# A decoder layer with an expert gather: row sums two groups later, rings of 2 and 3, finer steps of gates and queries

### What is the reference?

```python
y = mg[:, :, 0] * (o_nsa @ w_nsa_out) + mg[:, :, 1] * (o_gmlp @ w_gmlp_out)   # mg = sigmoid(merge_raw)
h = h + y @ w_mix_out
h = h + memory_cross_attention(rms_norm(h, g_xattn), rms_norm(mem, g_mem), w_xq, w_xkv, w_xo)
h = h + peer_ffn(rms_norm(h, g_peer), ...)
return rms_norm(h, g_final)

# peer_ffn, for a chunk of tokens: xc, the picked experts ec, their softmax gates gs
u = peer_u[ec]
a = gelu(jnp.einsum('btd,bted->bte', xc, u))
return jnp.einsum('bte,bted->btd', gs * a, peer_v[ec])
```

### What does the change do?

Row sums and weights of a tile 0 group come two groups behind its dots (`LAG0`), not one; U0 has two slots, V0 three, in the same 40 KB. A head's picks and its softmax gates are two steps, the second one group later (`topk_gate`, `soft`). A merge gate item is split into its two products (`mg` with a fourth field). The first two query products of tiles 1 to 3 are computed on two tiles ahead of the last tile's transposes (`xqa`) and on the third after them. The x tiles are loaded again once 12 of 16 `y` items are done, not 16, and ahead of the `mix` panels. At the end VectorE adds the last group's rows before the sum from PSUM, and ScalarE does a Sqrt ahead of the last norm.

```diff
-UG0, VG0 = 3, 2
+UG0, VG0 = 2, 3
+LAG0 = 2
@@ memory_part
+    if n > 1:
+        out = out[:-1] + [("xqa", ch, 0), ("xqa", ch, 1)] + out[-1:]
@@ first_part (second_part and the costs likewise)
-    out += spread(attention(0), spread([("mg", 0, c) for c in range(KD)], fill, cost), cost)
+    out += spread(attention(0), spread([("mg", 0, c, g) for c in range(KD) for g in range(2)], fill, cost), cost)
@@ buffers
-        U0 = [at(f"U0_{g}", [P, GE0, D], A + 8 * ((g - 1) % UG0)) for g in range(UG0)]
-        V0 = at("V0", [P, VG0, GE0, D], A + 24)
+        U0 = [at(f"U0_{g}", [P, GE0, D], A + 8 * g) for g in range(UG0)]
+        V0 = at("V0", [P, VG0, GE0, D], A + 16)
@@ sync
-                if name == ("xq", 1, 0):
-                    sp.wait_ge(y_ready, 2 * KD)
+                if name == ("mix", 1, 0):
+                    sp.wait_ge(y_ready, KD + 4)
                     for t in range(1, NT):
                         tile(t)
+                if name == ("xq", 1, 0):
+                    sp.wait_ge(y_ready, 2 * KD)
                     gain(2)
                     gain(3)
@@ gpsimd, second group of U for tile 1
-                        pool.wait_ge(dots0_done, (ALL0 - 2) * GE0)
+                        pool.wait_ge(dots0_done, (ALL0 - 1) * GE0)
@@ tensor
+            def query_part(ch, c, lo, hi):
+                name = ("xq", ch, c)
+                if lo == 0:
+                    begin(name)
+                dst = bank[:, bank_of[name][0], lo:hi]
+                ...
+                for k in range(KD):
+                    mm = pe.matmul(dst, w[:, k, c % 2 * P:(c % 2 + 1) * P], hnX[ch][:, k, lo:hi],
+                                   start=(k == 0), stop=(k == KD - 1))
+                if lo:
+                    filled(mm, name)
...
-                    all_turned(norm_no("x", t0 + n - 1) + 1)
-                    cols(it, i, lambda k: hnX[ch][:, k, :], w)
+                    all_turned(norm_no("x", t0 + n - 1) + (key == "xq"))
+                    if ch and i < 2:
+                        query_part(ch, i, *((0, w - P) if key == "xqa" else (w - P, w)))
+                    else:
+                        cols(it, i, lambda k: hnX[ch][:, k, :], w)
@@ scalar
+                if hd + 1 < PH and k == TOPK_AT + 1:
+                    soft(hd + 1)
                 beside(BESIDE[G][0])
...
                     next_head0(hd + 1)
-                    soft(hd + 1)
...
-                if k == TOPK_IN and b + 1 < NB:
+                if k == TOPK_IN + 1 and b + 1 < NB:
                     soft(PICKS0 + b + 1)
...
+            act.activation(pst[:, 3:4], eps_col[:], ACT.Sqrt)
             final_rms(NT - 1)
@@ vector
+            def topk_gate(q, slot):
                 dve.wait_ge(soft_exp, q + 1)
                 peer.link(dve.reciprocal(pst[:, 2:3], pst[:, 1:2]))
                 dve.tensor_scalar(gate[:, slot, :], ex[:], pst[:, 2:3], None, ALU.mult).then_inc(gate_ready, 1)
...
-            for G in range(ALL0 + 1):
+            for G in range(ALL0 + LAG0):
                 hd, k = divmod(G, NG0)
-                if G:
-                    weigh0(G - 1)
+                if G >= LAG0:
+                    dve.wait_ge(gate_ready, (G - LAG0) // NG0 + 1)
+                    weigh0(G - LAG0)
                 for j in range(GE0):
...
-                        if j == 0:
-                            beside(BESIDE[G][0])
-                    if G:
-                        add_row0(G - 1, j)
+                        beside(BESIDE[G][2 * j])
+                    if G >= LAG0:
+                        add_row0(G - LAG0, j)
...
                 if hd + 1 < PH and k == TOPK_AT:
                     topk0(hd + 1)
+                if hd + 1 < PH and k == TOPK_AT + 1:
+                    gate0(hd + 1)
...
-            link.link(add_out1(N1 - 1))
             g = NGRP - 1
...
             for j in range(GE):
                 e = (NG - 1) * GE + j
-                ins = dve.scalar_tensor_tensor(out=h[:, N1, :], in0=V1[g % VG][:, j, :],
-                                               scalar=wgt[:, e:e + 1], in1=h[:, N1, :], op0=ALU.mult, op1=ALU.add)
-                if j < GE - 1:
-                    link.link(ins)
-            ins.then_inc(out1_added, 1)
+                link.link(dve.scalar_tensor_tensor(out=h[:, N1, :], in0=V1[g % VG][:, j, :], scalar=wgt[:, e:e + 1],
+                                                   in1=h[:, N1, :], op0=ALU.mult, op1=ALU.add))
+            add_out1(N1 - 1).then_inc(out1_added, 1)
             final_norm(NT - 1)
```

More of the change, by code:

```diff
@@ L152, in results @@
     if k == "mg":
-        return [("m0", ch, i), ("m1", ch, i)]
+        return [(f"m{it[3]}", ch, i)]
     if k == "y":
@@ L162, in results @@
         return out + ([("xpt", ch, i - 2)] if 2 <= i < XH * n + 2 else [])
-    return [] if k == "vn" else [it]
+    if k == "xqa":
+        return [("xq", ch, i)]
+    return [] if k == "vn" or k == "xq" and ch and i < 2 else [it]
 def panels_of(it):
     k, ch, i = it[0], it[1], it[2] if len(it) > 2 else 0
-    if k in ("q", "kvc", "u", "xq"):
-        return [(k, ch, i // 2)]
+    if k in ("q", "kvc", "u", "xq", "xqa"):
+        return [(k[:2] if k == "xqa" else k, ch, i // 2)]
     if k in ("ks", "kw"):
@@ L219, in first_part @@
 def first_part():
-    cost = {"spatial": 2, "c": 4, "xk": 4, "xv": 7, "att": 3, "mg": 4, "norm": 3}
+    cost = {"spatial": 2, "c": 4, "xk": 4, "xv": 7, "att": 3, "mg": 2, "norm": 3}
     mem = norms("mem")
@@ L238, in second_part @@
     at = out.index(("c", 1, 0))
-    cost = {"att": 2, "ot": 1, "c": 5, "ks": 5, "kw": 5, "vsw": 4, "mg": 10}
-    out = out[:at] + spread(out[at:] + att, [("mg", 1, c) for c in range(EARLY_GATES)], cost)
+    cost = {"att": 2, "ot": 1, "c": 5, "ks": 5, "kw": 5, "vsw": 4, "mg": 5}
+    out = out[:at] + spread(out[at:] + att, [("mg", 1, c, g) for c in range(EARLY_GATES) for g in range(2)], cost)
     return out + [("ot", 1, NT - 1)] + [("y", 1, c) for c in range(KD)] + memory_part(1)
@@ L250, in interleaved @@
     cost = {"q": 5.2, "kvc": 6, "ks": 5.2, "kw": 5.2, "vsw": 4, "gates": 5.3, "v": 8, "vn": 5, "hid": 8, "u": 5.2,
-            "cmp": 2, "spatial": 3, "c": 5, "att": 2.4, "ot": 2, "mg": 10.5, "y": 6, "mix": 7.5, "norm": 3.5, "xq": 5.2,
+            "cmp": 2, "spatial": 3, "c": 5, "att": 2.4, "ot": 2, "mg": 5.2, "y": 6, "mix": 7.5, "norm": 3.5, "xqa": 3.5, "xq": 5.2,
             "xa": 2.6, "xo": 7.5, "q1": 5.2, "s1": 1.5, "t1": 12}
@@ L274, in panel_turns @@
             for p in panels_of(it):
-                used[p] = ("xo", 0, 1, 0) if it[0] == "xop" else results(it)[-1]
+                used[p] = ("xo", 0, 1, 0) if it[0] == "xop" else it if it[0] == "xq" else results(it)[-1]
     names = list(used)
@@ L638, in _ @@
                     sp.wait_ge(og_ready, NT)
+                if name == ("mix", 1, 0):
+                    sp.wait_ge(y_ready, KD + 4)
+                    for t in range(1, NT):
+                        tile(t)
                 if name == ("xq", 1, 0):
                     sp.wait_ge(y_ready, 2 * KD)
-                    for t in range(1, NT):
-                        tile(t)
                     gain(2)
@@ L830, in cols @@
                 product(name or it, lambda k: w[:, k, c % 2 * P:(c % 2 + 1) * P], act, KD, width)
+            def query_part(ch, c, lo, hi):
[3 more added lines that the diff above has]
+                dst = bank[:, bank_of[name][0], lo:hi]
+                pan = panels_of(name)[0]
+                has_panel(pe, pan)
+                w = panel(pan, KD, 256)
+                for k in range(KD):
[3 more added lines that the diff above has]
+                    filled(mm, name)
             def hidden(ch, i):
@@ L997, in item @@
                         wp = panel(name, KD, 256)
-                        for g in range(2):
+                        for g in (it[3:] or range(2)):
                             product((f"m{g}", ch, i), lambda k: wp[:, k, g * P:(g + 1) * P], hn, KD, w)
@@ L1011, in item @@
                     rows(it, lambda k: yT[ch][:, k, it[3] * P:(it[3] + 1) * P])
-                elif key == "xq":
-                    all_turned(norm_no("x", t0 + n - 1) + 1)
-                    cols(it, i, lambda k: hnX[ch][:, k, :], w)
+                elif key in ("xq", "xqa"):
+                    all_turned(norm_no("x", t0 + n - 1) + (key == "xq"))
[3 more added lines that the diff above has]
+                        cols(it, i, lambda k: hnX[ch][:, k, :], w)
                 elif key == "xa":
@@ L1657, in topk0, with gate0, gate1 @@
                 topk(hd, N1 + hd % 2, lambda p: bank[:, SCORES0, p * KEYS:(p + 1) * KEYS], scores0_done, hd + 1, hd - 1)
+            def gate0(hd):
+                topk_gate(hd, N1 + hd % 2)
+            def gate1(b):
+                topk_gate(PICKS0 + b, b % N1)
             def topk1(b):
@@ L1692, in beside @@
                         topk1(it[1])
+                        gate1(it[1])
                     elif it[0] not in ("q1", "s1"):
@@ L1696, in _ @@
             topk0(0)
```

(20 more changed lines are left out.)

### What does the profiler show before the change?

How to read it: one execution, slowest core, us unless ns; L and a number is a source line. 1 busy time by engine, 2 the same in 40 slices (tenths; PEclk the granted TensorE clock), 3 DMA queues, 4 the chain that set the end, 5 groups by cost and what they waited for, 6 DMA issues and landing times.

```text
span 2042.2 us, 18934 instructions
## 1 busy us (share of the span) xinstructions
PE 1713.9 (84%) x6032; PEld 1038.7 (51%) x6032; DVE 1228.6 (60%) x3103; ACT 554.5 (27%) x1245; POOL 1027.5 (50%) x1072
## 2 busy tenths in 40 slices
PE   7999988989889999687769899877777778777776
PEld 7988867766565657455434444333333333333322
DVE  1123137496775765755876666667666766676664
ACT  2262211043554312330312222222222222222221
POOL 0000023444332334432577777577777777777773
PEclk9799999789696999898879999999999989888998
DMA  9445558877564668765699999999999999999995
GB/s 382 164 158 214 182 193 317 309 272 287 199 232 145 213 243 330 266 214 190 229 362 420 420 420 420 417 415 418 418 420 420 420 419 416 419 419 420 420 419 227
DMA packets 165842, 656.89 MB, mean 322 GB/s; under 512 B 18672, under 2 KB 18928, under 8 KB 152944
## 3 DMA queue, kind: packets, MB, share of 16 engines
q0 software_dynamic: 147456, 536.94, 67.5%
q1 hardware_dynamic: 17136, 109.31, 13.8%
q10 hardware_dynamic: 1152, 9.44, 1.2%
HBM read 653.51 MB, written 2.10 MB: 321 GB/s over the span
## 4 chain that ended last, share of the span: by engine, by line
DMA 14%; POOL 12%; PE 11%; DVE 8%; issue 5%; ACT 1%; DVEq 0%; ACTq 0%; SPq 0%; POOLq 0%
PE bank L1122 9%; DMA V<-peer_v_dram,row_no 8%; POOL U L700 6%; DMA U<-peer_u_dram,row_no 6%; POOL V L700 5%; DVE U L1666 4%; PE bank L1072 2%; DMA pw<-peer_w_dram 0%; DVE hot L1642 0%; DVE hot L1644 0%; DVE sel L1646 0%; DVE h L1762 0%; ACT L1145 0%; DVE h L1686 0%; DVE hi L1618 0%
## 5 line engine op out<-in xcount | busy, mean ns | idle before, releaser
L1122 PE MATMUL bank<-V,diag 128*128 128x512 f32 x1520 | 736.1, 641 | 177.9 <-DMA V<-peer_v_dram,row_no 175.5
L700 POOL DMA_INDIRECT V<-peer_v_dram,row_no x512 | 509.5, 995 | 528.3 <-DVE h L1686 390.8
L1122 PEld LDWEIGHTS bank<-V,diag 128*128 128x128 f32 x1520 | 303.5, 204 | 598.3 <-issue 360.3
L700 POOL DMA_INDIRECT U<-peer_u_dram,row_no x512 | 506.1, 989 | 169.6 <-issue 130.1
L1666 DVE CUSTOM_DVE_ANT_0 U<-U,bank 128x1024 f32<-128x1024 f32 x384 | 445.6, 1216 | 194.6 <-DMA U<-peer_u_dram,row_no 194.5
L793 PE MATMUL bank<-hnT,W 128*128 128x128 f32 (+1 forms) x960 | 229.1, 401 | 6.2 <-DMA W<-w_panels_dram 5.4
L793 PEld LDWEIGHTS bank<-hnT,W 128*128 128x128 f32 x960 | 155.0, 204 | 73.5 <-issue 17.9
L1686 DVE SCALAR_TENSOR_TENSOR h<-V,wgt,h 128x1024 f32<-128x1024 f32 x128 | 163.9, 1281 | 2.7 <-DMA V<-peer_v_dram,row_no 2.5
L1666 DVE CUSTOM_DVE_ANT_0 U<-U,hp 128x1024 f32<-128x1024 f32 x128 | 155.8, 1218 | 10.2 <-DMA U<-peer_u_dram,row_no 10.1
L1311 ACT ACTIVATE diag<-ident,wgt 128x128 f32<-128x128 f32 x380 | 121.3, 389 | 102.0 <-PE bank L1122 91.2
L705 POOL COPY row_no<-eidx 128x16 uint32<-128x16 uint32 x32 | 7.6, 238 | 270.8 <-DVE eidx L1649 270.7
(11 more groups left out here) (207 smaller groups left out, 1933.5 us busy)
## 6 DMA issues: line engine op xcount, KB each, us to landing
W<-w_panels_dram SPq DMA_DIRECT2D x84, 1024.0 KB, 7.0
pw<-peer_w_dram SPq DMA_DIRECT2D x8, 1152.0 KB, 8.3
pw<-peer_w_dram ACTq DMA_DIRECT2D x8, 1152.0 KB, 8.1
U<-peer_u_dram,row_no POOLq DMA_INDIRECT x512, 8.0
V<-peer_v_dram,row_no POOLq DMA_INDIRECT x512, 7.9
h<-x_dram SPq DMA_DIRECT2D x7, 512.0 KB, 9.7
gain<-gains_dram SPq DMA_DIRECT2D x7, 512.0 KB, 11.2
out_dram<-hp SPq DMA_DIRECT2D x4, 512.0 KB, 6.3
```

The source lines that it names most:

```text
L700: pool.indirect_dma_start(dst, None, table, bass.IndirectOffsetOnAxis(ap=row_no[:, slot, e:e + 1], axis=0)).then_inc(signal, 16)
L1122: mm = pe.matmul(bank[:, OUT1[i] + n, :], diag1[:, g % 2, j, :], V1[g % VG][:, j, n * 512:(n + 1) * 512], start=(k == 0 and j == 0), stop= ...
```

### How fast was the old version?

| | before |
|---|---|
| median of 3 runs | 2042.19 us (2036.84 to 2042.98) |
| the profiled execution: its own time, its span | 2044.01 us, 2042.2 us |
| busy in the span: TensorE, VectorE, ScalarE, GpSimd | 1713.9, 1228.6, 554.5, 1027.5 us |
| software DMA queue (the gathers) | 536.94 MB, 67.5% of 16 engines' span |
| largest shares of the chain that ended last | DMA 14%, GpSimd 12%, TensorE 11%, VectorE 8% |

### What was expected?

The chain ends in the DMA-bound gathers of tiles 1 to 3; ahead of them, VectorE time freed counts only where TensorE is idle. Terms 7 + 9 + 4 + 6.5 = 26.5 us gave 2016 us, 8 times in 10 between 1996 and 2034.

### Faster or slower?

The kernel now needs 1.7% less time.

The changed kernel takes 2006.28 us (median of 6 runs, 2000.22 to 2009.27); the kernel before took 2039.3 us in the runs beside it. The ratio is 0.9834, 95% interval 0.9814 to 0.9854: 33 us less. The profiled execution took 2008.92 us, its span is 2007.2 us.

The account below looks back on a forecast made before the run.

Parts of the forecast that it names:

- The lag and the later softmax: Tile 0's groups: most of VectorE's 57.9 us wait for the Gelu should go; with the later softmax 7 us gained.
- Earlier x tiles: Ahead of the residual sum: VectorE's 12.4 us wait for x tiles, a chain held in TensorE's idle time; 9 us gained.
- query products ahead of the last transposes: Tiles 1 to 3: the transposes' second wait of 9.8 us gets work, 32 matmuls where 16 were; 4 us net.
- Halved gates only reorder: Merge gates split into two products: claimed only to reorder work, with no term in the sum.
- the surest term: Kernel's end: four row sums of 5.25 us ahead of the last matmul, 1.28 us table load off the chain; 6.5 us.
- The rival: Tile 0's 64 groups: two U buffers, each group waits 0.6 us for its gather; 38 us added, 2054 us; slower 0.06.

### Why was the prediction right in the total and wrong in its terms?

The prediction gave 2016 us (1996 to 2034). Measured were 2006.28 us, 33 us less than before. Direction and range held, the terms of the sum did not: that the total came near is luck, since gains priced too high were made up by others that were not priced at all. Four words are used below: the dense items are the work of tiles 1 to 3 that runs beside tile 0's gathers, the attention stage is their sparse attention (280.1 us of the kernel before), a merge gate is products on TensorE and ScalarE's Sigmoid of them, and the picks are VectorE's choice of a head's 16 experts.

- **The main cause was not in the sum: where the dense items are dealt out.** The function that deals the dense items out to tile 0's groups weighs each by its place in a cost sum. The two new query items alone raise that sum from 641.9 to 648.9, and by that function 58 of 61 attention, merge gate and output-transpose items move one or two quarters of a group ahead (in the whole change, with halved gates, it is 648.3). With only the early tiles, the query items and the new end (row sums ahead of the sum from PSUM, the early Sqrt) on the kernel before, the kernel took 2013.68 us, against 2038.29 us with the new end alone: 24.6 of the 33 us. 18.4 us of these lie in the attention stage (280.3 and 261.9 us), which the tiles and queries themselves do not touch, as they come after it; the deal is all that they change there. Of the rest, 2.9 us lie where tiles and queries act and 4.4 us between the memory scores and the first picks of tile 1. Before, two of the six early gates stood in the first place of the group ahead of a head's picks, and VectorE waited 5.3 and 6.4 us for a Gelu that ScalarE did only after the gate's Sigmoid; at the new places both waits are gone, and VectorE's waits for the Gelu in the stage fell from 22.2 to 9.5 us, of which 8.5 stand at a new place, near 469 us. The Trainium skill, "PSUM — Partial Sum Buffer", section "Engine vs sequencer instructions", says that the queues of ScalarE, VectorE and GpSimd are strictly first in, first out; the trace agrees, the 0.20 us Gelu stood behind a Sigmoid that waited 4.67 us.
- **What of the deal shortens the stage isn't shown.** That these two waits are what counts is read from the rows; no run took them away by themselves. TensorE's long gap at the picks stayed (6.00 us with the end alone, 6.46 with tiles and queries). Nor is the new deal the only way: with tiles and queries put back in the changed kernel the cost sum is 641.3, the gates, as halves, begin at their old places, and the stage took 259.5 us all the same. Whether the halves or the lag of the row sums do it there, no run separates.
- **What the waits cost beside idle time.** Of the 18.4 us, 5.4 are less idle time of TensorE (27.1 to 21.7) and 13.0 are less busy time for the same work. Between 600 and 660 us its granted clock was 0.63 with the new end alone and 0.74 with tiles and queries too. In both it fell around TensorE's gap at the picks, and in slices of 10 us it stood at 0.50, the level of 1.2 GHz, from 610 to 640 us with the new end alone and from 600 to 630 us with tiles and queries too. The first had further low slices, 0.61 at 550 and at 640 us, where the second was at 1.00. That the waits brought the fall is the order of the rows; no run changed the clock by itself.
- **The lag and the later softmax, 7 us, failed.** Row sums two groups behind their dots were to take away most of VectorE's wait for the Gelu. That wait of 57.9 us did go to 9.2 us. But with lag and rings put back alone the kernel took 2007.27 us, with the softmax put back alone 2008.07 us, both within the intervals of the whole change. With the lag back VectorE waited 34.9 us for the Gelu and the time stood: in its timeline no idle time of TensorE of 2 us or more lies in any of these waits.
- **Earlier x tiles 9 us, query products ahead of the last transposes 4 us: right parts, wrong sizes.** VectorE's wait for the x tiles, 12.4 us, went, and TensorE's wait ahead of the transposes went from 16.0 us in two to 4.9 in one. But the stretch they lie in, from the residual sum to the memory scores, shrank only from 82.9 to 78.7 us, 4.2 where 13 were forecast. Put back alone they cost 17.4 us; of the 14.0 us that the profiled executions differ, 4.6 lie in that stretch and 4.6 in the attention stage ahead of it.
- **"Halved gates only reorder", a gain of nothing, failed.** With whole gates again the kernel took 2017.34 us, 11 us more. The attention stage is 6.7 us longer there (261.6 and 254.9 us), but it began 3.9 us earlier (408.5 and 412.4 us), and the two profiled executions differ by 2.4 us only; so where the 11 us lie isn't shown. With the halves TensorE's gap at the picks is 3.70 us where 6.09 were.
- **The end, "the surest term", was mis-sized: about 3 us, not 6.5.** Alone it gave a ratio of 0.9986 (0.9974 to 0.9999), 0.2 to 5.3 us. The four row sums were to move ahead of the last matmul, but they also need the last V rows, which landed 14.72 us after their issue, as the chain of waits of the changed kernel shows:

```profile
1979.83 14.72 DMA V<-peer_v_dram,row_no
...
1994.57 1.30 DVE h L1801
```

  TensorE's last products ended at 1996.40 us by the profile, so only 1.8 us of the 5.25 run ahead of their end. With the table load of 1.28 us out of the chain that makes 3.1 us: from the last product to the end of the span it is 13.9 us before (2028.32 to 2042.2) and 10.8 us after (1996.40 to 2007.2).
- **The rival did not come.** Two U buffers instead of three were feared to add 38 us of waiting for gathers. VectorE's wait for U rows of tile 0 rose from 10.1 to 18.6 us on the page, and with the buffers and the lag put back the time did not change.

### What carries over to other kernels?

When one list is dealt out over another by costs, any new item moves all the others: compare where they land, not only what was edited, and try a part by itself on the old kernel too; with parts put back one at a time the attention stage stayed between 248 and 262 us, and the cause did not show. A wait of an engine that is not the bottleneck is worth only what TensorE loses behind it; 35 us of waiting came back here without a change of the time. Before moving work ahead of a last event, look for the second event that it also waits for.

### What did the runs show of the hardware?

- The same 1060 matmuls of the attention took 253.1 to 253.2 us of TensorE's busy time at a granted clock of 0.81 over the stage, and 240.2 us at 0.85. Beside 5.4 us of idle time TensorE thus had 13.0 us more of busy time for the same work, which the idle time alone would not have told.
- With tiles, queries and end alone TensorE stood idle for 6.46 us until 603.04 us. From 610 to 630 us it was then busy all the time at a granted clock of 0.50, the level of 1.2 GHz; from 640 us on it was at 1.00.
- The last V rows of the changed kernel landed 14.72 us after their issue, where the median of a V gather over the kernel before is 7.9 us.
- The switch of ScalarE's table at the end cost 1.28 us in the trace of the kernel before, with 0.02 us or less between it and the instructions on either side. The Trainium skill, "ScalarE: Activation LUTs", section "What ACT_TABLE_LOAD costs", gives about 1.28 us for the load and 1.38 us more for a drain; the load agrees, the drain does not show in this place, and the measurement decides.
